# Joining the experts' output inside each branch, and unread products on TensorE beside the norms

## What was changed

Three things change. (1) The join of x with the experts' output, and the squares of the norm behind it, move into each arm: VectorE joins tile m as soon as TensorE has scattered its pair of tiles, and ScalarE squares two tiles in one instruction instead of one. (2) `keep_going` issues products of two constants into a PSUM bank that nobody reads: 4 behind the mixer's norm sum, 4 behind the first experts' stage, and in rg, gla and the first ffn 6 ahead of the norm sum of the residual and 4 behind it; none inside the routing. (3) The last two parts of one modulation move from between the mixer's last two pairs of residual tiles into the routing, ahead of the wait for its products.

```diff
-PE_ARM, V_ARM, S_ARM = 200, 160, 120
+PE_ARM, V_ARM, S_ARM = 200, 190, 140
...
+            def keep_going(bank, count):
+
+                for _ in range(count):
+                    pe.matmul(bank[:, 0:T], mean_all, tab[:, 0:T], start=True, stop=True)
...
                 gathered_square(norm, banks[4])
+                keep_going(banks[2], 4)
                 PE.mark(("end", "p", "mix", l))
...
-                    mean_square(norm, range(KT), banks[5 if l == DEPTH - 1 else 2])
+                        twice_normed(squared)
+                    mean_square(norm, range(KT), banks[5 if l == DEPTH - 1 else 2], squared)
...
                 assert ends == (PE.n, GATE_UP.n, DOWN.n)
+                if l == 0:
+                    keep_going(banks[3], 4)
                 PE.mark(("end", "p", "moe", l))
...
                 project_out("rg", "rg_out", rg.xc, NORM_OF["rg", 0] + 1, "rg_gated")
+                keep_going(banks[5], 6)
                 mean_square(NORM_OF["rg", 0] + 2, range(KT), banks[7])
+                keep_going(banks[5], 4)
                 PE.mark(("end", "p", "rg", 0))
...
                 project_out("gla", "gla_out", gl.o, NORM_OF["gla", 1] + 1, "gla_normed")
+                keep_going(banks[5], 6)
                 mean_square(NORM_OF["gla", 1] + 2, range(KT), banks[7])
+                keep_going(banks[5], 4)
...
                 gathered_square(n + 1, banks[4])
                 if l + 1 < DEPTH:
+                    keep_going(banks[2], 6)
                     mean_square(n + 2, range(KT), banks[7])
+                    keep_going(banks[2], 4)
...
-                    if g in (1, 2):
+                    if g == 1:
                         more()
                 V.mark(("end", "v", "mix", l))
...
                 fill(mo.gath[:, :, :, HALF_SLOTS:], 0.0)
+                ada(12 * l + 13, (2, 3))
                 vec.wait_ge(*at("route", l))
...
+                def join(m, done, event):
+
+                    vec.wait_ge(*at(*done))
+                    stt(x[:, m, :], moe_out(m), m_[:, 40 + m:41 + m], x[:, m, :], ALU.mult, ALU.add, (event, norm, m))
+
                 with vec.If(flag < 1):
                     gathered_experts(l)
+                    for m in range(KT):
+                        join(m, ("scatter", l, m | 1), "x_gathered")
                     vec.wait_ge(*V.now())
                     vec.sem_inc(V.sem, n0 + V_ARM - V.n)
...
                 with vec.Else():
                     dense_experts(l)
+                    for m in range(KT):
+                        join(m, ("d_down", l, N_EXPERTS - 1), "x_dense")
...
-                vec.wait_ge(*at("experts", l))
-                for m in range(KT):
-                    stt(x[:, m, :], moe_out(m), m_[:, 40 + m:41 + m], x[:, m, :], ALU.mult, ALU.add, ("x", norm, m))
...
+                def square_joined(joined, squared):
+
+                    logs()
+                    for m in range(0, KT, 2):
+                        square_x(norm, m, 2, (joined, norm, m + 1), squared)
+
                 with sc.If(flag < 1):
                     gathered_experts(l)
+                    square_joined("x_gathered", "sq_gathered")
...
-                logs()
-                for m in range(KT):
-                    square_x(norm, m, 1, ("x", norm, m))
```

More of the change, by code:

```diff
@@ L458, in token_bank, with mean_square @@
                 ins.then_inc(*PE.tick(*events))
-            def mean_square(n, ks, bank):
+            def mean_square(n, ks, bank, squared="sq"):
                 for k in ks:
-                    pe.wait_ge(*at("sq", n, k))
+                    pe.wait_ge(*at(squared, n, k))
                     pe.matmul(bank[:, 0:T], mean_all, squares[:, k, :], start=(k == 0),
@@ L993, in moe, with twice_normed @@
                 norm = NORM_OF["moe", l] + 1
-                def twice_normed():
+                def twice_normed(squared):
                     pe.wait_ge(*at("final_weights"))
                     for k in range(KT):
-                        pe.wait_ge(*at("sq", norm, k))
+                        pe.wait_ge(*at(squared, norm, k))
                         ins = pe.matmul(banks[3][:, 0:T], final[:, k:k + 1].broadcast_to([P, P]), squares[:, k, :],
@@ L1003, in twice_normed, with arm_ends @@
                     ins.then_inc(*PE.tick(("ms", norm + 1, KT - 1)))
-                def arm_ends():
+                def arm_ends(squared):
                     pe.sem_inc(PE.sem, n0 + top - PE.n)
@@ L1010, in arm_ends @@
                     if l == DEPTH - 1:
-                        twice_normed()
-                    mean_square(norm, range(KT), banks[5 if l == DEPTH - 1 else 2])
+                        twice_normed(squared)
+                    mean_square(norm, range(KT), banks[5 if l == DEPTH - 1 else 2], squared)
                 with pe.If(flag < 1):
@@ L1016, in moe @@
                     pe.wait_ge(*PE.now())
-                    arm_ends()
+                    arm_ends("sq_gathered")
                 ends = PE.n, GATE_UP.n, DOWN.n
@@ L1023, in moe @@
                     pe.wait_ge(*DOWN.now())
-                    arm_ends()
+                    arm_ends("sq_dense")
                 assert ends == (PE.n, GATE_UP.n, DOWN.n)
+                if l == 0:
+                    keep_going(banks[3], 4)
                 PE.mark(("end", "p", "moe", l))
@@ L1702, in moe @@
                 n0, before_arms = V.n, ADA.n
+                m_ = mod(l)
+                norm = NORM_OF["moe", l] + 1
+                def join(m, done, event):
+                    vec.wait_ge(*at(*done))
+                    stt(x[:, m, :], moe_out(m), m_[:, 40 + m:41 + m], x[:, m, :], ALU.mult, ALU.add, (event, norm, m))
                 with vec.If(flag < 1):
                     gathered_experts(l)
+                    for m in range(KT):
+                        join(m, ("scatter", l, m | 1), "x_gathered")
                     vec.wait_ge(*V.now())
@@ L1714, in moe @@
                 V.n = n0 + V_ARM
-                m_ = mod(l)
-                norm = NORM_OF["moe", l] + 1
-                vec.wait_ge(*at("experts", l))
-                for m in range(KT):
-                    stt(x[:, m, :], moe_out(m), m_[:, 40 + m:41 + m], x[:, m, :], ALU.mult, ALU.add, ("x", norm, m))
                 V.mark(("end", "v", "moe", l))
@@ L1916, in shifted, with square_x @@
                     act(h[:, k, :], h[:, k, :], ACT.Identity, ("h", n, k), bias=m[:, shift_at + k:shift_at + k + 1])
-            def square_x(n, k, count, ready):
+            def square_x(n, k, count, ready, squared="sq"):
                 if ready is not None:
@@ L1923, in square_x @@
                     sc.wait_ge(*at("ms", n - 1, KT - 1))
-                act(squares[:, k:k + count, :], x[:, k:k + count, :], ACT.Square, *[("sq", n, k + j) for j in range(count)])
+                act(squares[:, k:k + count, :], x[:, k:k + count, :], ACT.Square, *[(squared, n, k + j) for j in range(count)])
             def conv_first(bank, outs, weight_of, bias_of, done, *events):
@@ L2132, in moe @@
                     dense_experts(l)
+                    square_joined("x_dense", "sq_dense")
                     sc.wait_ge(*S.now())
```

## The computation

```python
for layer in range(DEPTH):                        # first stack
    mod = c_act @ w_ada[layer] + b_ada[layer]
    sh_mix, sc_mix, g_mix, sh_ffn, sc_ffn, g_ffn = jnp.split(mod[:, None, :], 6, axis=-1)
    h = (rmsnorm(x, norm_mix_g[layer]) * (1.0 + sc_mix) + sh_mix)
    x = x + g_mix * token_mixer(h, ...)
    h = (rmsnorm(x, norm_ffn_g[layer]) * (1.0 + sc_ffn) + sh_ffn)
    x = x + g_ffn * hierarchical_moe(h, ...)      # 32 experts, 2 per token
x = rmsnorm(x, final_norm_g)
for i in range(DEPTH):                            # second stack
    h = rmsnorm_2(x, norm_g[i, 0]) * (1.0 + sc_m) + sh_m
    y = rglru_mixer(h, ...) if i == 0 else gla_mixer(h, ...)
    x = x + gt_m * rmsnorm_2(y, norm_g[i, 1])
    h = rmsnorm_2(x, norm_g[i, 2]) * (1.0 + sc_f) + sh_f
    x = x + gt_f * rmsnorm_2(conv_ffn(h, ...), norm_g[i, 3])
```

## Where the time went without the edit

| | |
|---|---|
| time, median of 3 runs | 1727.58 us (1724.09 to 1730.81) |
| the profiled execution's own time | 1724.15 us |
| its span | 1722.1 us |
| mean granted TensorE clock | 0.978 |
| TensorE busy | 1630.1 us (95%) |
| VectorE busy | 758.5 us (44%) |
| ScalarE busy | 421.2 us (24%) |
| mean DMA rate | 259 GB/s |

### One profiled run, no edit

The page is one execution under the profiler, slowest core; times in us unless marked ns, Lnnn a source line. Parts: engine busy times, 40 slices in busy tenths (PEclk is TensorE's granted clock), DMA queues, the critical chain, the costliest instruction groups (busy, mean ns, idle before and its releaser), DMA issues. The chain is left out here.

```text
span 1722.1 us, 18809 instructions
## 1 busy us (share of the span) xinstructions
PE 1630.1 (95%) x7372; PEld 1121.2 (65%) x7372; DVE 758.5 (44%) x1463; ACT 421.2 (24%) x682; POOL 36.4 (2%) x35
## 2 busy tenths in 40 slices
PE   3999899999989998999999999999998999899997
PEld 3767743333367677433333787888886778788886
DVE  7777633232147776332221466566632551333301
ACT  4234211111032442111110372322202223322211
POOL 0100000000000000000000000000000000000000
PEclk9999889999999998999999999999999999999999
DMA  9558659999951685699999438577683224233240
GB/s 402 241 214 326 242 212 399 422 421 421 421 220 49 237 327 217 257 401 421 422 420 425 172 145 343 218 299 310 262 325 147 98 98 147 98 147 147 101 168 25
DMA packets 54527, 446.30 MB, mean 259 GB/s; under 512 B 6304, under 2 KB 6304, under 8 KB 6944
## 3 DMA queue, kind: packets, MB, share of 16 engines
q1 hardware_dynamic: 54432, 445.00, 64.4%
HBM read 443.93 MB, written 1.05 MB: 258 GB/s over the span
## 5 line engine op out<-in xcount | busy, mean ns | idle before, releaser
L450 PE MATMUL bank<-normed,weight_ring 128*128 128x256 f32 x1728 | 379.1, 383 | 16.5 <-ACT normed L1892 16.5
L450 PEld LDWEIGHTS bank<-normed,weight_ring 128*128 128x128 f32 x1728 | 331.4, 192 | 63.9 <-DVE normed L1229 18.0
L1266 DVE SCALAR_TENSOR_TENSOR weight_ring<-weight_ring,parameter_table 128x1024 f32<-128x1024 f32 x192 | 240.8, 1300 | 27.8 <-DMA weight_ring<-weights 27.8
L827 PE MATMUL bank<-weight_ring,arena 128*64 128x512 f32 x1024 | 244.4, 601 | 1.4 <-DVE arena L1237 1.4
L1237 DVE COPY arena<-bank 128x512 f32<-128x512 f32 (+4 forms) x136 | 74.6, 549 | 335.3 <-PE bank L750 97.6
L1892 ACT ACTIVATE arena<-bank,parameter_table 128x256 f32<-128x256 f32 (+1 forms) x182 | 101.4, 557 | 407.9 <-PE bank L450 205.4
L1229 DVE SCALAR_TENSOR_TENSOR arena<-bank,parameter_table,arena 128x255 f32<-128x255 f32 (+2 forms) x236 | 113.8, 482 | 178.8 <-ACT arena L1892 172.1
L1896 ACT ACTIVATE arena<-bank 128x512 f32<-128x512 f32 (+1 forms) x120 | 68.2, 569 | 429.1 <-PE bank L750 126.9
L531 PE MATMUL bank<-normed,weight_ring 128*128 128x256 f32 (+1 forms) x672 | 154.2, 384 | 0.0
L1189 PE MATMUL bank<-arena,weight_ring 128*128 128x256 f32 x704 | 152.3, 379 | 0.0
L827 PEld LDWEIGHTS bank<-weight_ring,arena 128*64 128x64 f32 x1024 | 66.0, 136 | 122.4 <-issue 122.3
(11 more groups left out here) (166 smaller groups left out, 1382.1 us busy)
## 6 DMA issues: line engine op xcount, KB each, us to landing
weight_ring<-weights SPq DMA_DIRECT2D x310, 1024.0 KB, 11.9
weight_ring<-weights SPq DMA_DIRECT2D x43, 2048.0 KB, 9.1
weight_ring<-weights SPq DMA_DIRECT2D x16, 1408.0 KB, 6.7
parameter_table<-table SPq DMA_DIRECT2D x1, 3679.0 KB, 33.5
residual<-x_t SPq DMA_DIRECT2D x1, 1024.0 KB, 14.2
y_t<-residual SPq DMA_DIRECT2D x4, 256.0 KB, 2.1
parameter_table<-table SPq DMA_DIRECT2D x1, 728.0 KB, 4.5
weight_ring<-weights SPq DMA_DIRECT2D x2, 32.0 KB, 25.1
```

Of the source, the lines that this page charges most:

```text
L450: ins = pe.matmul(bank[0:width, (m - m0) * T:(m - m0 + 1) * T], w[:, k, m * P:m * P + width], rhs[:, k, :], start=start, stop=(k == nk - 1 ...
L827: ins = pe.matmul(bank[64 * j:64 * j + 64, :], mo.gath[:, half, k, rows:rows + EXPERT_STEP], wv[:, 2 * kk + j, :], start=(k == 0), stop=(k ...
L1266: vec.scalar_tensor_tensor(out=w, in0=w, scalar=col("one"), in1=row, op0=ALU.mult, op1=ALU.mult, accum_out=mods[:, 4 * j + m:4 * j + m + 1 ...
```

## Timing with the edit

The kernel now needs 1.0% less time.

Six runs of the kernel after have a median of 1707.51 us (1706.48 to 1714.20), six of the kernel before 1728.82 us (1722.90 to 1730.81). The ratio is 0.9899, with a 95% interval of 0.9879 to 0.9919: 1% less time. (The ratio is an estimate from single runs; the quotient of the two medians is 0.9877.) Measured again in a later session, five runs of the kernel after have a median of 1708.80 us beside 1725.18 us of before, ratio 0.9907 (0.9888 to 0.9926).

What follows compares the result with a forecast made beforehand. TensorE bounds the kernel, losing time at norm waits and by a lower clock behind them. 3.6 - 1 + 5.5 + 1.2 + 1.7 + 4 + 1.5 = 16.5 us, less 1.5 for delays, gives 1712.5 us, range 1705 to 1722.

Steps and rivals of the forecast that it cites:

- The waits and the clock that it named: Between stages: TensorE waits for a norm, then runs some microseconds at a lower clock; all these waits lie on the path.
- The joins start during the last scatter and save 2.8 us a layer: Experts' end: joining from the last scatter's first pair on brings x some 2.8 us forward, 5.5 us in two layers.
- Moving the modulation parts brings the mixer's norm 1.8 us forward, at a cost of 0.5 us in the routing: Mixer's end: norm 1.8 us sooner, 3.6 us in two layers, less 0.5 us a layer for VectorE before the routing's wait.
- Unread products hold the clock: 2 us in each routing: Routing, two layers: its 7.01 us would be nearer 5 with the clock held, 2 us in each.
- 1.2 + 1.7 us around the end of rg: Rg's end: norm sum 6.42 to some 5.2 us, gaining 1.2; the 704 passes behind it, about 1.7 above full rate.
- 1.5 us in gla, the first ffn and the first experts together: Gla, the first ffn and the first experts' end: perhaps 1.5 us gained together.
- The way to slower, products at half rate that outlast their waits: Unread products: clock falls anyway, they outlast waits by 1.8 us three times and 1.2 us six times; about 1732 us.

## Looking back

### Why the prediction was right

The main cause of the 1% is that TensorE is held up less by the norms between the stages, in two ways that each bring well over half of it alone: the norms end sooner, and TensorE's clock falls less while it waits and behind the wait. The moved joins and modulation parts without any unread products left a ratio of 0.9921, the unread products alone 0.9930, both together 0.9899 and, in a later session, 0.9907. In microseconds of 1728 that is about 13.7, 12.1 and 16 to 17.4, with intervals of some 4 us on each figure. So the two overlap, but by how much is open: 8 to 10 us by these ratios, 1.5 to 6.4 us by the medians beside those of before (11.8 and 11.0 us alone, 16.4 to 21.3 us together). In the traces the overlap stands in the stretches from the mixer's output products to the experts' first products: some 2.7 us shorter a layer with either alone, 3.9 us with both, so that some 3 us are counted twice over the two layers.

The prediction was 1712.5 us, 15 us less than before, within 1705 to 1722; the kernel took 1707.51 us, 16 to 17.4 us less by the ratios. The waits and the clock that it named are the ones that changed. That the sum came so near is in part luck: it added its terms as if none took from another, most terms came out a little smaller, the gain behind the first experts was partly given back, and the last stages, counted with part of 1.5 us, gave anywhere from 0.2 to 4.45 us. Its terms:

- *The joins start during the last scatter and save 2.8 us a layer.* Right, a little large. Without unread products behind it, the way from the last scatter to the next stage fell from 13.40 to 10.47 us after the first experts and from 13.25 to 11.31 us after the second. The eight joins take 4.60 us instead of 4.12: each still runs 0.48 us, but they start 0.59 us apart instead of 0.52, also where both tiles of a pair have long been there.
- *Moving the modulation parts brings the mixer's norm 1.8 us forward, at a cost of 0.5 us in the routing.* The first half is right: from the mixer's output products to the routing it took 34.8 us with the parts moved and 36.8 with them back. The cost was under-sized: VectorE takes up the routing's result 1.06 us after the products end in the first trace of the kernel after, 0.04 us with the parts put back; and with the parts put back the routing took 14.4 to 14.7 us in three cases and 16.7 in a fourth, with them moved 15.4 to 16.4, which is 1 us a layer on average. The net worth of the move is 3.73 us by the medians with and without it on one chip, and 1.8 us by the stretches from mixer to experts; 2.6 was predicted.
- *Unread products hold the clock: 2 us in each routing.* The mechanism is right. The routing's products take 4.74 to 6.12 us behind the unread products (the fillers), under 4.8 us in seven cases of twelve, and 7.01 us without them. With the fillers alone the routing is 2.5 us a layer shorter than before (14.9 against 17.4 us on average). With the moved parts in place it is only some 1.2 us shorter (16.1 us with them, 17.3 without), since VectorE is then late itself.
- *1.2 + 1.7 us around the end of rg.* Measured 2.60 us (243.91 to 241.31), in every trace with the products.
- *1.5 us in gla, the first ffn and the first experts together.* This is the term that was mis-sized, twice. Behind the first experts the products brought nothing that the runs resolve: leaving those four out gave 0.9893, with them it was 0.9899 and 0.9907. They start 2.4 to 3.2 us after TensorE's last product, which no semaphore explains, and hold back the next stage, whose first tile is ready by then. In the first trace of after they run at half rate (3.78 us; the granted clock from 497 to 500 us is 0.51), in the second at full rate (1.99 us). From the first ffn's sum to the end, on the other hand, the products give 0.2 us by the trace of before, but 4.45 us by that of the kernel without products (414.02 to 409.57). The first is one of the faster executions of its kernel, which the prediction took for the usual one (1724.15 us; the runs of before reach from 1720.57 to 1731.29 us); the second is the slowest of its four (1722.36 us, median 1715.84). So the worth of the products there lies between the two, and no run fixes it.
- *The way to slower, products at half rate that outlast their waits,* happened at one of the nine places where a batch of them stands, and in some executions only.

That the clock falls in these places is shown by the granted clock. The two windows are the ends of the first ffn and of gla; the columns are the window, its length, the busy time of TensorE, its weight loads, VectorE, ScalarE and GpSimd, then the granted clock, the DMA share and GB/s. Without any unread products:

```profile
1300.00:1340.00 40.00, 34.06 (x130) 22.84 (x129) 13.66 (x25) 10.64 (x19) 0.00 (x0) 0.91 0.23 91
1445.00:1500.00 55.00, 49.26 (x206) 41.71 (x205) 14.19 (x26) 19.97 (x34) 2.53 (x2) 0.91 0.28 100
```

The kernel after:

```profile
1300.00:1340.00 40.00, 37.72 (x158) 26.41 (x158) 17.24 (x30) 13.46 (x22) 0.00 (x0) 1.00 0.19 63
1445.00:1500.00 55.00, 52.60 (x238) 44.52 (x237) 16.12 (x30) 20.50 (x34) 2.54 (x2) 1.00 0.31 115
```

0.91 is a mean of stretches at 1.2 GHz and at 2.4 GHz; 1.00 is 2.4 GHz throughout. In the trace of before the same windows show 0.96 and 0.97. The Trainium skill, "TensorE: Matmul & The Clock Gate", section "What's actually happening", has the clock at half unless TensorE is active, by a monitor that runs free of the kernel, so that the point of change differs from run to run. The traces agree: one kernel's routing products took 4.75 us in one execution and 5.69 us in another, behind the same fillers.

Not settled by an experiment: what delays TensorE behind the experts. Elsewhere the unread products start right behind the sum, and this place alone follows the two arms of a branch; no run took the branch away. The traces point to the loading of the instructions behind the arms. In all eight a 16 KB transfer on a queue that carries instructions sets out 0.2 to 1.2 us after the start of the sum's last product, and in the five that have unread products here these start 1.48 to 1.50 us after that transfer has landed, however long it took (0.92 to 1.46 us). The delay is there without them too: at the other six stages the first product starts 0.14 to 0.15 us after its first tile is ready, behind the two branches 0.6 to 1.5 us after. The Trainium skill, "Advanced Engine Details and Errata", section "Control Flow Timing", gives about 51 ns for a branch. No run here shows that figure, and it would not cover the 2.4 to 3.2 us seen.

### What to carry to other kernels

Where TensorE idles a few microseconds for a norm, both shortening the wait and filling it with unread products pay, but each takes part of the other's gain: price them together. Count the fillers so that they end before the awaited tile, and look whether they can start in time: behind the branch here they could not. Work moved off one engine's critical wait lands ahead of another; read the destination's slack at the speed that the rest of the change will give it, not at the old one.

### What was not expected of the hardware

At the same wait the clock fell in one execution and not, or later, in another. Between executions of one kernel the mean granted clock of before ranged from 0.972 (1729.70 us) to 0.980 (1720.75 us). In the stretches with fillers ahead of and behind the norm sum the length repeats to 0.05 us over six traces (409.52 to 409.57); without them two traces lay 4.32 us apart. So a single profile can hide, or invent, several microseconds, and the profiled execution's own time should be held against the others first.
